# Query block: squares two slots ahead, four staging buffers, index pairs in twos; key block: turned keys copied by ScalarE

**Profiler page.** How to read it: one execution, slowest core, us unless ns; L and a number is a source line. 1 busy time by engine, 2 the same in 40 slices (tenths; PEclk the granted TensorE clock), 3 DMA queues, 4 the chain that set the end, 5 groups by cost and what they waited for, 6 DMA issues and landing times. The chain is left out here.

```text
span 2958.2 us, 44036 instructions; the slowest of 8 cores (2932.2 to 2958.2 us)
## 1 busy us (share of the span) xinstructions
PE 2551.0 (86%) x14616; PEld 1245.6 (42%) x14880; DVE 1435.0 (49%) x2565; ACT 1075.0 (36%) x1577; POOL 570.0 (19%) x1556
## 2 busy tenths in 40 slices
PE   3485759999989897967899889977999999999998
PEld 1141324343333333435666665433444444444443
DVE  4130316656666666864554674362433533524425
ACT  1322336666556563214444883122211121121122
POOL 0361666544333321220000000010000000000000
PEclk8797979999999998989999999989999999999999
DMA  9588755554544322433012955121744444444433
GB/s 212 86 129 163 150 116 120 116 109 89 93 96 82 84 45 45 82 84 102 1 30 94 174 142 151 21 34 24 114 86 70 73 86 73 70 86 76 68 57 128
DMA packets 191931, 270.82 MB, mean 92 GB/s; under 512 B 54112, under 2 KB 153696, under 8 KB 185056
## 3 DMA queue, kind: packets, MB, share of 16 engines
q0 software_dynamic: 86096, 145.07, 31.2%
q1 hardware_dynamic: 105616, 122.92, 15.2%
HBM read 374.69 MB, written 38.34 MB: 140 GB/s over the span
## 5 line engine op out<-in xcount | busy, mean ns | idle before, releaser
L1692 DVE TENSOR_TENSOR x<-pw,x 128x512 f32<-128x512 f32 x544 | 373.3, 691 | 609.2 <-PE pw L1765 508.1
L1079 PE MATMUL pm<-wk,QdT 128*128 128x512 bf16 x1997 | 491.8, 392 | 3.0 <-issue 0.4
L1821 PE MATMUL pq<-OT,regM 128*128 128x512 bf16 x2009 | 446.1, 381 | 9.8 <-ACT regM L1665 5.2
L1765 PE MATMUL pw<-regM,QdT 128*128 128x512 bf16 x2006 | 442.1, 379 | 2.2
L1014 DVE TENSOR_SCALAR_CACHE_REDUCE OT<-OT,bis 128x2048 uint8<-128x2048 f32 (+3 forms) x216 | 390.9, 1810 | 17.9 <-DVE OT L1014 0.5
L1261 ACT ACTIVATE P<-pS 128x1024 bf16<-128x1024 f32 (+7 forms) x352 | 285.0, 830 | 169.5 <-PE pS L1401 144.6
L945 ACT ACTIVATE regM<-pz 128x1024 bf16<-128x1024 f32 x288 | 288.2, 1025 | 125.9 <-PE pz L1107 125.9
L1671 ACT ACTIVATE pq<-pq 128x512 f32<-128x512 f32 x128 | 74.5, 582 | 683.9 <-PE pq L1821 683.9
L1079 PEld LDWEIGHTS pm<-wk,QdT 128*128 128x128 bf16 x2048 | 204.6, 101 | 247.0 <-issue 27.6
L1821 PEld LDWEIGHTS pq<-OT,regM 128*128 128x128 bf16 x2048 | 200.3, 98 | 251.9 <-issue 13.2
L1765 PEld LDWEIGHTS pw<-regM,QdT 128*128 128x128 bf16 x2048 | 200.7, 98 | 241.4
(11 more groups left out here) (232 smaller groups left out, 2645.2 us busy)
## 6 DMA issues: line engine op xcount, KB each, us to landing
m<-x_all SPq DMA_DIRECT2D x64, 512.0 KB, 4.9
QdT<-xT POOLq DMA_DIRECT2D x64, 512.0 KB, 6.7
regM<-w_up POOLq DMA_DIRECT2D x16, 2048.0 KB, 16.0
regM<-w_down POOLq DMA_DIRECT2D x16, 2048.0 KB, 12.9
Vd_scr<-regM SPq DMA_DIRECT2D x16, 516.0 KB, 9.9
V<-Vd_scr SPq DMA_DIRECT2D x8, 1032.0 KB, 7.6
wk<-xq SPq DMA_DIRECT2D x8, 1024.0 KB, 27.3
wk<-wk_side POOLq DMA_DIRECT2D x2, 4096.0 KB, 55.9
```

The lines of the kernel that those rows point to most:

```text
L1079: op = pe.matmul(pm[u % 2][:], lhsT=xB[t % 2][:, c, :], rhs=wk[:, c, 384 + 512 * i:896 + 512 * i], start=c == 0, stop=c == 15)
L1692: dve.tensor_tensor(out=xs_, in0=pw[k % 4][:], in1=xs_, op=ALU.add).then_inc(added.up(), 1)
L1765: op = pe.matmul(o_, lhsT=aT[ch % 2][:, fb, qs], rhs=wd[ch % 2][:, fb, g * 512:(g + 1) * 512], start=4 * i + fb == 0, stop=4 * i + fb == n ...
L1821: op = pe.matmul(pq[:, b * 512:b * 512 + 512], lhsT=wu[ch % 2][:, c, fb * 128:(fb + 1) * 128], rhs=hT[:, c, half * 512:half * 512 + 512], ...
```

**Starting point.**

- median of 3 runs: 2952.11 us (2947.97 to 3159.09)
- profiled execution, its own time: 2959.77 us
- its span: 2958.2 us, cores 2932.2 to 2958.2
- PE, DVE, ACT, POOL busy, whole span: 86%, 49%, 36%, 19%
- PE busy, 110 to 200 us: 65.28 us of 90, granted clock 0.82
- PE busy, 200 to 300 us: 58.71 us of 100, granted clock 0.78, DMA share 0.91
- PE, ACT and DVE busy, 600 to 700 us: 94.22, 62.03 and 60.99 us of 100, granted clock 0.98
- PE, ACT and DVE busy, 1100 to 1200 us: 80.77, 33.15 and 67.43 us of 100, granted clock 0.88

**Reference program.**

```python
h = rmsnorm(x, g_mix[l])
c_q, c_kv, k_rope, q_d, k_d, v_d, q_idx, k_idx, w_idx = jnp.split(h @ w_in[l], offsets, axis=-1)
a = mla_mixer(c_q, c_kv, k_rope, ...)      # q = rmsnorm(c_q) @ w_qb, 8 heads
bb = dsa_mixer(q_d, k_d, v_d, q_idx, k_idx, w_idx, positions)
# in dsa_mixer, for each block of queries (16 index heads of 64):
logits = relu(einsum('bqhd,bkd->bqhk', q_idx, k_idx) * 64 ** -0.5)
score = einsum('bqhk,bqh->bqk', logits, w_idx)     # then the top 256 admissible keys
...
x = x + concat([a, bb]) @ w_out[l]
x = x + memory_cross_attention(...); x = x + square(relu(rmsnorm(x) @ w_up)) @ w_down
return rmsnorm(x, g_final)
```

**Patch.** Query block: the list `order` now has `C` further ahead of `P` (tile s of `C` stands before tile s - 4 of `P`; it stood before tile s - 2), the buffers `tok` grow from 3 to 4, and the staging `qst` of the latent products from 2 to 4, each with its own semaphore. Key block: the pairs of index heads stand in twos at the same place of the list (Z Z W W, where Z W alternated), and the copies of the turned keys from PSUM (`T1`, `T2`) go from VectorE to ScalarE, with a semaphore `c_ev` of their own; the masks (`MP`) stay on VectorE and `t_ev`. All share the one PSUM tile `ptb`.

```diff
-            qst = [spaceW.take(BF16, 512) for _ in range(2)]
-            rst = spaceW.take(BF16, 4, 128)
+            qst = [spaceW.take(BF16, 512) for _ in range(4)]
...
-            order = [("F", 1)]
-            for s in range(NQ):
-                order += [("C", s)] + ([("TC", s - 1)] if s else [])
-                if s >= 2:
-                    order += [("P", 1, s - 2)] + ([("TP", 1, s - 4)] if s >= 4 else [])
-            order += [("TC", 7), ("F", 2), ("P", 1, 6), ("TP", 1, 4), ("FB",), ("F16",), ("P", 1, 7), ("TP", 1, 5)]
+            order = [("F", 1), ("C", 0), ("C", 1), ("TC", 0), ("C", 2), ("TC", 1), ("C", 3), ("TC", 2)]
+            for s in range(4, NQ):
+                order += [("C", s), ("P", 1, s - 4), ("TC", s - 1)] + ([("TP", 1, s - 6)] if s >= 6 else [])
+            order += [("P", 1, 4), ("TC", 7), ("TP", 1, 2), ("F", 2), ("P", 1, 5), ("TP", 1, 3), ("FB",), ("F16",), ("P", 1, 6), ("TP", 1, 4), ("P", 1, 7), ("TP", 1, 5)]
...
-                tok = [space1.take(BF16, 512) for _ in range(3)]
+                tok = [space1.take(BF16, 512) for _ in range(4)]
...
-                            if k >= 2:
-                                w.wait_ge(st_qn[k % 2], 16 * (k // 2))
-                            act.activation(out=qst[k % 2], in_=bank(e)[:], func=AF.Copy).then_inc(p_ev.up(), 1)
+                            if k >= 4:
+                                w.wait_ge(st_qn[k % 4], 16 * (k // 4))
+                            act.activation(out=qst[k % 4], in_=bank(e)[:], func=AF.Copy).then_inc(p_ev.up(), 1)
...
-            zpos += [lo + (START[s] - lo) * (i + 0.7) / n for i in range(n)]
+            zpos += [lo + (START[s] - lo) * (i - i % 2 + 1.2) / n for i in range(n)]
...
+                        elif kind == "T2":       # ScalarE; these two go from VectorE
+                            t = e[1]
+                            ts = slice(t * 128, (t + 1) * 128)
+                            w.wait_ge(t_full, turn[e] + 1)
+                            act.activation(out=regM[:, 16384:28672].rearrange("p (a k) -> p a k", a=3)[:, :, ts], in_=ptb[:, 0:3, :], func=AF.Copy)
+                            act.activation(out=kidx[:, ts], in_=ptb[:, 3, :], func=AF.Copy).then_inc(c_ev.up(), 1)
+                        elif kind == "T1":
+                            t = e[1]
+                            w.wait_ge(t_full, turn[e] + 1)
+                            if t % 2 == 0 and t >= 2:
+                                w.wait_ge(st_kd, 16 * (t // 2))
+                            act.activation(out=KdS[:, :, (t % 2) * 128:(t % 2 + 1) * 128], in_=ptb, func=AF.Copy).then_inc(c_ev.up(), 1)
...
-                        if u >= 1:
-                            w.wait_ge(t_ev, u)
+                        if u >= 1 and turns[u - 1][0] == "MP":
+                            w.wait_ge(t_ev, mp_n[turns[u - 1][1:]] + 1)
+                        elif u >= 1:
+                            w.wait_ge(c_ev, c_turn[turns[u - 1]] + 1)
```

More of the change, by code:

```diff
@@ L412, in build_program @@
                 (w16_in, wqb_in, p_full, p_ev, x_sq, x_var, x_rs, k_sq, k_var, k_rs, k_n, r_mul, r_add, t_full, t_ev, folded, st_tp0, st_tp1, st_tp2, st_tp3,
-                 st_qr, st_qn0, st_qn1, xn_in0, xn_in1) = sems(
+                 st_qr, st_qn0, st_qn1, st_qn2, st_qn3, xn_in0, xn_in1) = sems(
                     "w16_in", "wqb_in", "p_full", "p_ev", "x_sq", "x_var", "x_rs", "k_sq", "k_var", "k_rs", "k_n", "r_mul", "r_add", "t_full", "t_ev", "folded",
-                    "st_tp0", "st_tp1", "st_tp2", "st_tp3", "st_qr", "st_qn0", "st_qn1", "xn_in0", "xn_in1")
-                xn_in, st_tp, st_qn = (xn_in0, xn_in1), (st_tp0, st_tp1, st_tp2, st_tp3), (st_qn0, st_qn1)
+                    "st_tp0", "st_tp1", "st_tp2", "st_tp3", "st_qr", "st_qn0", "st_qn1", "st_qn2", "st_qn3", "xn_in0", "xn_in1")
+                xn_in, st_tp, st_qn = (xn_in0, xn_in1), (st_tp0, st_tp1, st_tp2, st_tp3), (st_qn0, st_qn1, st_qn2, st_qn3)
                 halves = [(t, i) for t in range(8) for i in range(2)]
@@ L447, in _ @@
                             w.wait_ge(p_ev, done(e))
-                            sp.dma_start(out=Qn_scr[:, h, half * 512:half * 512 + 512], in_=qst[qn_n[e] % 2]).then_inc(st_qn[qn_n[e] % 2].up(16), 16)
+                            sp.dma_start(out=Qn_scr[:, h, half * 512:half * 512 + 512], in_=qst[qn_n[e] % 4]).then_inc(st_qn[qn_n[e] % 4].up(16), 16)
                     for b in range(4):
                         w.wait_ge(st_tp[b], 128)
-                    for b in range(2):
-                        w.wait_ge(st_qn[b], 128)
+                        w.wait_ge(st_qn[b], 64)
                     w.wait_ge(st_qr, 16)
@@ L501, in _ @@
                             H, hd, half = (8, 64, 8) if b <= 2 else (4, 128, 16)
-                            rope(e, heads(tok[p_n[e] % 3], H), H, half, s, 2 * half)
+                            rope(e, heads(tok[p_n[e] % 4], H), H, half, s, 2 * half)
                             if s == 7 and b in (1, 2):
@@ L548, in _ @@
                             pv = heads(bank(e)[:], H)
-                            if j >= 3:
-                                w.wait_ge(t_full, turn["TP", PS[j - 3][1], PS[j - 3][2]] + 1)
-                            act.activation(out=heads(tok[j % 3], H)[:, :, cols:hd], in_=pv[:, :, cols:hd], func=AF.Copy, scale=stq[:, s, 3:4])
+                            if j >= 4:
+                                w.wait_ge(t_full, turn["TP", PS[j - 4][1], PS[j - 4][2]] + 1)
+                            act.activation(out=heads(tok[j % 4], H)[:, :, cols:hd], in_=pv[:, :, cols:hd], func=AF.Copy, scale=stq[:, s, 3:4])
                             if k >= 2:
@@ L666, in _ @@
                                 w.wait_ge(r_add, rope_n["P", e[1], s] + 1)
-                                from_ = tok[p_n["P", e[1], s] % 3]
+                                from_ = tok[p_n["P", e[1], s] % 4]
                             else:
@@ L728, in build_program @@
         use = {e[:-1]: k for k, e in enumerate(prods)}
-        turn = {e: k for k, e in enumerate(e for e in order if e[0] in ("T1", "T2", "MP"))}
+        turns = [e for e in order if e[0] in ("T1", "T2", "MP")]
+        turn = {e: k for k, e in enumerate(turns)}
+        c_turn = {e: k for k, e in enumerate(e for e in turns if e[0] != "MP")}
         rope_n = {}
@@ L772, in build_program @@
             stk = sb(st, "stk", [128, 4], F32)
-            (z_in, sq_in, x_sq, x_var, x_rs, p_full, p_ev, k_sq, k_var, k_rs, k_n, r_mul, r_add, r_dup, t_full, t_ev, z_full, r_done, weighed, s_done, d_done, b_mm, b_st,
+            (z_in, sq_in, x_sq, x_var, x_rs, p_full, p_ev, k_sq, k_var, k_rs, k_n, r_mul, r_add, r_dup, t_full, t_ev, c_ev, z_full, r_done, weighed, s_done, d_done, b_mm, b_st,
              m_done, st_kd, st_vd, st_m0, st_m1, ta_in0, ta_in1, tb_in0, tb_in1, qi_in0, qi_in1, ones, kv_in, kv_fold, v_fold) = sems(
-                "z_inK", "sq_in", "x_sq", "x_var", "x_rs", "p_full", "p_ev", "k_sq", "k_var", "k_rs", "k_n", "r_mul", "r_add", "r_dup", "t_full", "t_ev", "z_full",
+                "z_inK", "sq_in", "x_sq", "x_var", "x_rs", "p_full", "p_ev", "k_sq", "k_var", "k_rs", "k_n", "r_mul", "r_add", "r_dup", "t_full", "t_ev", "c_ev", "z_full",
                 "r_done", "weighed", "s_done", "d_done", "b_mm", "b_st", "m_done", "st_kd", "st_vd", "st_m0", "st_m1", "ta_in0", "ta_in1", "tb_in0",
@@ L813, in _ @@
                                 sp.dma_start(out=Vd_scr[:, :, t - 1:t + 1, :].rearrange("h p t c -> p h t c"), in_=VdS).then_inc(st_vd.up(16), 16)
-                                w.wait_ge(t_ev, turn[e] + 1)
+                                w.wait_ge(c_ev, c_turn[e] + 1)
                                 sp.dma_start(out=KdT_scr[:, :, (t - 1) * 128:(t + 1) * 128], in_=KdS).then_inc(st_kd.up(16), 16)
@@ L818, in _ @@
                             k = mp_n[s, kb]
-                            w.wait_ge(t_ev, turn[e] + 1)
+                            w.wait_ge(t_ev, k + 1)
                             sp.dma_start(out=maskT_scr[:, 4 * kb:4 * kb + 4, s, :], in_=mT[k % 2]).then_inc(st_m[k % 2].up(16), 16)
@@ L973, in _ @@
                             dve.tensor_scalar(out=ckvn, in0=c32[:, 0:256], scalar1=stk[:, 2:3], scalar2=None, op0=ALU.mult).then_inc(k_n.up(), 1)
[L974 to L985, removed]
                         elif kind == "MM":
@@ L1101, in _ @@
                             w.wait_ge(qi_in[s % 2], 16 * (s // 2 + 1))
-                            w.wait_ge(t_ev, turn["T2", 4 * kb + 3] + 1)
+                            w.wait_ge(c_ev, c_turn["T2", 4 * kb + 3] + 1)
                             if n >= 2:
```

**Estimate beforehand.** The prediction took TensorE's waits as the bound, small in the key block and large in the query block. Its terms, -36 - 15 + 8 - 18 + 6 = -55 us, gave 2897 us, range 2868 to 2935.

**Effect.** The kernel now needs 4.2% less time.

| | before | after |
|---|---|---|
| median | 2950.70 us | 2827.40 us |
| ratio | | 0.9582, 95% interval 0.9560 to 0.9604 |
| profiled execution, span | 2958.2 us | 2823.9 us |
| key block begins (first projection, mean of 8 cores) | 356.5 us | 299.4 us |
| key block lasts (first projection to last score product, mean of 8 cores) | 782.7 us | 714.4 us |

The kernel is 4.2% faster, some 123 us. The gain has two parts: 57 us in front of the key block and 68 us in it. Nothing is given back behind them. The prediction had 43 us for the first and 12 us for the second.

The account below looks back on a forecast made before the run.

Parts of the forecast that it names:

- the one on the key block: Key block: score products gain 18 us from pairs in twos, and copies moved to ScalarE cost 6 us.
- minus 18: Key block: with pairs in twos the score bank's drain gets twice the time, saving 18 of 27.5 us lost.
- I price the two by what TensorE waits for: Query block and key block: the gain in each was estimated from TensorE's waits.
- plus 6: Key block: turned-key copies give ScalarE, 60% busy, some 50 us more work, adding 6 us of new waits.
- The strongest way to the other side: Key block: ScalarE holds relus and evictions behind transposes waiting for GpSimd, 1.5 us at 64 turns, plus 96 us.
- minus 36: Query block, first products: with squares two slots ahead, eight products take some 37 us instead of 73, saving 36 us.
- minus 15: Query block, latent products: four staging buffers instead of two return about 15 us of TensorE's 21.0 us wait for ScalarE.
- 8 given back: Query block: the third column block starts sooner, under the weight loads, which costs 8 us.
- The net of 7: Query block: 15 us returned by four staging buffers, with 8 us given back under the weight loads.

**Why the prediction was wrong.**

It forecast 2897 us and named 2868 to 2935 us; the kernel takes 2827.4 us. The direction was right. The step that failed is the one on the key block, with 12 us of gain where 68 were measured. The main cause of the measured gain is the one line that puts the pairs of index heads in twos: it shortens the key block by 57.7 us. About half of that (28 us) is the drain of the score bank, with the slow products behind it, and most of the rest (23 us) the fixed price of each group of products that use 64 rows of the array. Squares two slots ahead are next, with 41 us on the slowest core.

- **Index pairs in twos: "minus 18".** The main cause of what was missed. With this one line added, the key block shortened from 781.0 to 723.3 us, 57.7 us. The prediction saw only half of what the line does. The half it saw is the time for ScalarE to drain the single score bank, and it set this at 18 of 27.5 us waited. With the drain time alone added (the pairs alternate as before, only the first score product of each unit of eight pairs stands one slot later) the block lost 27.6 us, from 777.6 to 750.0 us (both on cores 4 to 7). That is as much as the wait, though other waits grew meanwhile: on core 5 TensorE's idle time fell from 73.2 to 54.0 us only. The slow products behind such waits, which the prediction did not price, make up most of the difference: counted from the starts on that core, as what each product took beyond its time at the full clock, they cost some 9 us less (an estimate). After one such wait of 2.78 us in the kernel before, the granted clock in the next 4.1 us was 0.58, and eight projection products took 3.4 us from start to start, against 1.8 us. Not every such wait is followed by slow products: behind two of 2.2 us the granted clock was 1.00.
- **What it left out: the change between products of 64 and 128 rows, priced at nothing.** The logit products use 64 rows of the array, all others in the block 128. Each group of them costs about 0.1 us on entry and 0.1 us on exit, as the starts show (two take 0.32 us until the score products start, four take 0.54; a run of eight projections takes 1.82 us until a logit product follows, 1.73 when a 128-row product does). The twos halve the groups from 288 to 144: an estimate of 29 us from these starts. With the twos kept, but logits and scores alternating inside them, so that there are 288 groups again, the block was 739.4 us instead of 716.0 (both on cores 4 to 7), 23 us longer. The row of the logit products before showed 8.9 us of wait, all for the relus of ScalarE, and nothing of this price; "I price the two by what TensorE waits for" was the wrong rule here, since the loss stood inside what is called busy.
- **Turned-key copies on ScalarE: "plus 6".** Neither the cost nor the feared hold-up came. With the copies moved and nothing else in the block, it was 779.0 against 781.0 us; on top of the twos, 714.4 against 723.3. So 2 to 9 us of gain, where two kernels with the same key block differ by 4; whether the copies gain anything stays open. About 1.0 us for the copy of 1,024 elements was right (1.02 us at 583.46 us), but the work added to ScalarE in the block was 37 us (445.8 to 483.2 us busy) and not 50. The list puts a pair's score products two pairs behind its logit products, which leaves room for such a copy. The strongest way to the other side, ScalarE's relus held behind transposes, did not come: TensorE's waits for the relus stayed at 8.2 us (8.9 before).
- **ScalarE's squares two slots ahead of the first products: "minus 36".** Right in mechanism, a little small: eight products went from 72.9 to 32.0 us, minus 41. The 73 us it started from are right; its 11.8 us for each of the six slow ones are not, since from the first to the seventh (98.83 to 164.38 us) a slot takes 10.9. After the change a slot takes 3.68 us (104.75 to 108.43 us), as long as TensorE needs for it, and not the 4.6 that I allowed for.
- **Four staging buffers: "minus 15", and 8 given back.** The latent products went from 46.6 to 23.3 us; put back to two buffers, the whole kernel took 2848 us or more, and the key block began 17 us later (10 to 12 against the other kernels with four buffers), after some 7 us had been won back in the stage behind. The net of 7 that the prediction had was too small, by 3 to 10 us. It priced the waits: TensorE's wait for ScalarE in the latent products fell from 21.0 to 6.2 us, about the forecast 15. It left out the clock, which rose from a granted 0.67 to 0.93 there. The 8 us given back were hardly seen: from the latent products to the key block the slowest core took 105.0 us before (255.75 to 360.8) and 106.7 after (191.64 to 298.35).

Sum by block: ahead of the key block 43 us forecast, 57 measured (50 to 52 in three other kernels with the same query block; why they differ stays open); in the key block 12 forecast, 68 measured. Nothing else moved: all that follows the last score product takes 1806 us before and 1808 us after.

**What to carry to other kernels.**

Before a stretch in which TensorE is 94% busy is called full, take starts instead of durations: how long does a group of n products take until the next starts, and how long do 2n? What is left at n = 0 is a fixed price for leaving the group, here 0.1 us; the run ahead of the group shows the price of entering it in the same way, another 0.1 us, and before the change both were paid at 288 places. Products that use another number of rows of the array than their neighbours should stand together, as many as the buffers allow. And a single PSUM bank that one engine fills and another drains wants its drain placed two slots before the next fill, which here was worth 28 us with no new buffer at all.

**What the runs showed of the hardware.**

- A change between 64-row and 128-row products costs about 0.1 us in each direction: the weight load at the change starts 0.01 us ahead of its product, where it otherwise starts 0.22 us ahead. The profile books the gap as busy, since the last product's record reaches over it.
- The two 64-row products of a pair, one on each half of the rows, together take the time of one: 0.22 us for two more of them (0.54 less 0.32 us), and 0.43 us for two 128-row products of the same width (0.87 us less 0.44 us).
- A short wait can be followed by a lower clock. Kernel before, window 442.5 to 446.6 us, right behind a wait of 2.78 us: granted clock 0.58, between 0.93 and 1.00 around it (columns as in the windows above):

```profile
428.00:438.00 10.00, 9.84 (x49) 4.02 (x48) 0.49 (x2) 3.98 (x8) 9.06 (x22) 0.93 0.24 59
442.50:446.60 4.10, 3.89 (x10) 1.28 (x10) 3.37 (x8) 0.98 (x2) 3.96 (x10) 0.58 0.50 151
447.00:451.00 4.00, 3.93 (x22) 1.86 (x22) 0.22 (x1) 2.36 (x4) 1.63 (x4) 1.00 0.10 28
```

It does not follow every such wait. The same kernel waits 2.21 us for the score bank before 996.51 us, and keeps the full clock:

```profile
996.50:1000.50 4.00, 3.99 (x22) 1.81 (x23) 4.00 (x2) 1.81 (x2) 2.30 (x6) 1.00 0.38 105
```

TensorE's clock has two levels, 1.2 and 2.4 GHz; 0.58 is a mean of stretches at either. The 0.43 us from start to start of a projection product (3.4 us for eight) belong to the lower, the 0.22 us (1.73 us for eight) to the higher.
